# A third gated tile by whole products, and two modulation columns per weight in two more stages

## The edit

In the wide FFNs tile 2 is computed whole, from its own weight block (`f_third`, split into third_high and third_low, which lie where the output sums Y lie), by the new `third_block`; the seven-product tiles start at 3. The lists of work in `wide_first` of ScalarE and VectorE are reordered for it. In the stages "o" and ("m", 2) two modulation columns are loaded and reduced per weight instead of one. The layout of the weights on the host is cut accordingly.

```diff
--- before.py
+++ after.py
@@ -78,6 +78,8 @@
         self.extra = self.four and not wide
 
         self.halves = name == ("out", 3, 2)
+
+        self.two_columns = name == "o" or name == ("m", 2) or name[0] in ("up", "dn")
 
 
 
@@ -151,7 +153,7 @@
 
 WIDE_FFN = (1, 3)
 
-WIDE_J, WIDE_Q = range(2, 22), range(16)
+WIDE_J, WIDE_Q = range(3, 22), range(16)
 
 WIDE_STEPS = [_x for _j in WIDE_J for _x in [("i", _j)] + [("o", _j - 4)] * (4 <= _j < 20)]
 
@@ -203,9 +205,10 @@
             i = 2 * l + f
             if i in WIDE_FFN:
                 add(("in", i, 0), [A["f_pair"][l, g] for g in range(2)], 8, 256)
+                add(("third", i), [A["f_third"][l]], 8, 256, raw=True, ring=False)
                 for what, n in WIDE_STEPS:
                     if what == "i":
-                        add(("wide", i, n), [A["f_wide"][l, n - 2]], 8, 256, raw=True, ring=False)
+                        add(("wide", i, n), [A["f_wide"][l, n - 3]], 8, 256, raw=True, ring=False)
                     else:
                         add(("piece", i, n), [A["f_piece"][l, n]], 4, 256, raw=True, ring=False)
             for q, nk in enumerate((8, 8, 6)):
@@ -314,6 +317,9 @@
         with nc.sbuf_tensor("HH", [128, 8, 512], F32R) as HH, nc.sbuf_tensor("HL", [128, 8, 512], F32R) as HL, \
                 nc.sbuf_tensor("YT", [128, 8, 512], F32) as YT:
             pass
+        with nc.sbuf_tensor("below_third", [128, 8192], F32), nc.sbuf_tensor("third_high", [128, 2048], F32R) as third_high, \
+                nc.sbuf_tensor("third_low", [128, 2048], F32R) as third_low:
+            pass
         with nc.sbuf_tensor("pair_high", [128, 2048], F32R) as pair_high, nc.sbuf_tensor("pair_low", [128, 2048], F32R) as pair_low:
             pass
         with nc.sbuf_tensor("below_rows", [128, 6144], F32), nc.sbuf_tensor("xrows", [128, 512], F32R) as xrows, \
@@ -634,7 +640,7 @@
                     sp.dma_start(big(14336, 2048), A["w_rg"]).then_inc(rg_landed, 16)
                 elif s.name not in ("cmp", "gr", "mk", "mv"):
                     mod()
-                    if s.name[0] in ("up", "dn"):
+                    if s.two_columns:
                         mod()
             for half in range(2):
                 for k in range(8):
@@ -1256,6 +1262,7 @@
 
                 if f == 1:
                     run(st_of[("in", i, 0)], XH, XL, xw(r))
+                    third_block(i)
                     for what, n in WIDE_STEPS:
                         (wide_block if what == "i" else wide_piece)(i, n)
                     pe.wait_ge(*at("gu", i, 20))
@@ -1273,6 +1280,18 @@
                     link(r, (r[0], r[1] + 1) if r[1] < 2 else (1, 0))
 
 
+            def third_block(i):
+
+                pe.wait_ge(*at("third_low", i))
+                for t in range(2):
+                    dst = wide_banks(2)[t]
+                    for k in range(8):
+                        cs = slice(256 * k + 128 * t, 256 * k + 128 * t + 128)
+                        mm(dst[:, :], third_high[:, cs], XH[:, k, :], start=k == 0, stop=False)
+                        mm(dst[:, :], third_high[:, cs], XL[:, k, :], start=False, stop=False)
+                        x = mm(dst[:, :], third_low[:, cs], XH[:, k, :], start=False, stop=k == 7)
+                    x.then_inc(*TE.up(("third", i, t)))
+
             def wide_block(i, j):
 
                 chain, side = wide_banks(j)
@@ -1290,13 +1309,14 @@
                     y.then_inc(*TE.up(("product", i, j, n), *names))
 
                 def of_t(a):
-                    if j == 2:
+                    if j == WIDE_J[0]:
                         pe.wait_ge(*at("t_low", i, a))
                     return t_split[a]
 
                 last = j == WIDE_J[-1]
                 if j >= 4:
                     pe.wait_ge(*at("gu", i, j - 2))
+                if j >= 5:
                     pe.wait_ge(*at("gate_sum", i, j - 2))
                 product(1, "A11", (XH[:, 0:4, 0:256], XL[:, 0:4, 0:256]), chain[:, 0:256], True)
                 product(5, "S1", of_t(1), side[:, 256:512], True)
@@ -1930,7 +1950,7 @@
                     act.wait_ge(*at("unit_sum", i, j, unit))
                 first = st_of[("in", i, 0)].split[1]
                 of = {"A11": 2, "S1": 5, "S2": 6, "S4": 3, "A22": 4}[unit]
-                act.wait_ge(*(at("product", i, j - 1, of) if j > 2 else at("split_free", first - 1 + WIDE_HOMES[unit][0])))
+                act.wait_ge(*(at("product", i, j - 1, of) if j > WIDE_J[0] else at("split_free", first - 1 + WIDE_HOMES[unit][0])))
                 actf(wide_home(i, unit, n)[0], wide_raw(i, j, unit, n), ACT.Copy).then_inc(*AC.up(("unit_high", i, j, unit)))
 
             def piece_split(i, q, t):
@@ -1964,22 +1984,34 @@
                     act.wait_ge(*at("t_raw", i, a))
                     actf(t_split[a][0], t_raw[a], ACT.Copy).then_inc(*AC.up(("t_high", i, a)))
 
+                def silu(n, mark, bank, *free):
+                    act.wait_ge(*at(*mark))
+                    if n >= 2:
+                        act.wait_ge(*at("hl", i, n - 2))
+                    actf(gate_tile(n)[:, :], bank[:, :], ACT.Silu).then_inc(*AC.up(("silu", i, n), *free))
+
+                first, b = WIDE_J[0], st_of[("third", i)].b[0]
                 t_high(1)
                 t_high(3)
-                unit_high(i, 2, "A11", "A12")
+                unit_high(i, first, "A11", "A12")
                 t_high(2)
-                unit_high(i, 2, "S1")
-                unit_high(i, 2, "S2")
+                act.wait_ge(w_landed[b % 3], 16 * (b // 3 + 1))
+                act.wait_ge(*at("h_new", (l, 1), 7))
+                actf(third_high[:, :], wslots[b % 3][:, :], ACT.Copy).then_inc(*AC.up(("third_high", i)))
                 act.wait_ge(*at("xl", r, LOWS[7]))
                 t_high(4)
+                unit_high(i, first, "S1")
                 for n in range(2):
                     o = s.o[n][0]
-                    act.wait_ge(*at("mm", o))
-                    actf(tmps[n][:, :], banks[s.bank[o]][:, :], ACT.Silu).then_inc(*AC.up(("ev", o), ("silu", i, n)))
-                unit_high(i, 2, "S4", "S3")
-                unit_high(i, 2, "A22")
+                    silu(n, ("mm", o), banks[s.bank[o]], ("ev", o))
+                unit_high(i, first, "S2")
                 act.wait_ge(*at("gu", i, 0))
                 wide_high(i, 0)
+                act.wait_ge(*at("gu", i, 1))
+                wide_high(i, 1)
+                unit_high(i, first, "S4", "S3")
+                unit_high(i, first, "A22")
+                silu(2, ("third", i, 0), wide_banks(2)[0])
 
             def wide_cycle(i, j):
 
@@ -2950,26 +2982,32 @@
                     dve.wait_ge(*at("t_high", i, a))
                     tt(t_split[a][1], t_raw[a], t_split[a][0].bitcast(F32), ALU.subtract).then_inc(*DV.up(("t_low", i, a)))
 
-                def gate_up(n):
+                def gate_up(n, mark, bank, *free):
+                    dve.wait_ge(*at(*mark))
+                    dve.wait_ge(*at("silu", i, n))
+                    tt(gate_tile(n)[:, :], gate_tile(n)[:, :], bank[:, :], ALU.mult).then_inc(*DV.up(("gu", i, n), *free))
+
+                first, b = WIDE_J[0], st_of[("third", i)].b[0]
+                dve.wait_ge(*at("third_high", i))
+                tt(third_low[:, :], wslots[b % 3][:, :], third_high[:, :].bitcast(F32), ALU.subtract).then_inc(
+                    *DV.up(("third_low", i), ("w_free", b)))
+                early_sums(i, first)
+                unit_low(i, first, "A11", "A12")
+                t_low(1)
+                unit_low(i, first, "S1")
+                late_sums(i, first)
+                for n in range(2):
                     o = s.o[n][1]
-                    dve.wait_ge(*at("mm", o))
-                    dve.wait_ge(*at("silu", i, n))
-                    tt(tmps[n][:, :], tmps[n][:, :], banks[s.bank[o]][:, :], ALU.mult).then_inc(*DV.up(("ev", o), ("gu", i, n)))
-
-                early_sums(i, 2)
-                unit_low(i, 2, "A11", "A12")
-                t_low(1)
-                unit_low(i, 2, "S1")
-                late_sums(i, 2)
+                    gate_up(n, ("mm", o), banks[s.bank[o]], ("ev", o))
                 t_low(2)
-                unit_low(i, 2, "S2")
+                unit_low(i, first, "S2")
+                wide_low(i, 0)
                 t_low(3)
-                gate_up(0)
+                wide_low(i, 1)
                 t_low(4)
-                gate_up(1)
-                unit_low(i, 2, "S4", "S3")
-                unit_low(i, 2, "A22")
-                wide_low(i, 0)
+                unit_low(i, first, "S4", "S3")
+                unit_low(i, first, "A22")
+                gate_up(2, ("third", i, 1), wide_banks(2)[1])
 
             def wide_cycle(i, j):
 
@@ -3790,9 +3828,9 @@
     d["f_in"] = np.stack([_blocks(_order(f("ffn_w_in_2")[l, 0], gu), 256) for l in range(2)])
     pairs = [t for i in range(22) for t in (i, 22 + i)]
```

(6 more changed lines are left out.)

## The computation

```python
def swiglu(h, w_in, w_out):
    gate, up = jnp.split(h @ w_in, 2, axis=-1)      # w_in 1024 x 5632
    return (jax.nn.silu(gate) * up) @ w_out

mod = (jax.nn.silu(c) @ mod_w[l] + mod_b[l]).reshape(bsz, N_SUB, 3, D_MODEL)
...
x = post_add(x, swiglu(pre(x, 0), ffn_w_in[l, 0], ffn_w_out[l, 0]), 0, FFN_RES)
...
x = post_add(x, swiglu(pre(x, 2), ffn_w_in[l, 1], ffn_w_out[l, 1]), 2, FFN_RES)
```

## Where the time went without the edit

| | |
|---|---|
| median of 3 runs | 3418.5 us (3416.06 to 3419.27) |
| the profiled execution's own time | 3421.16 us |
| its span | 3419.3 us |
| PE busy | 3336.5 us (98%) |
| DVE busy | 1949.1 us (57%) |
| ACT busy | 1370.9 us (40%) |
| chain of waits, share of PE | 88% |
| low part of a 128x2048 weight on DVE (mean) | 2170 ns |
| high part of it on ACT (mean) | 1754 ns |
| one modulation column on DVE (mean of 144) | 1376 ns |

### Profiler output for the unedited kernel

The page is one execution under the profiler, slowest core; times in us unless marked ns, Lnnn a source line. Parts: engine busy times, 40 slices in busy tenths (PEclk is TensorE's granted clock), DMA queues, the critical chain, the costliest instruction groups (busy, mean ns, idle before and its releaser), DMA issues.

```text
span 3419.3 us, 43271 instructions
## 1 busy us (share of the span) xinstructions
PE 3336.5 (98%) x17661; PEld 2697.3 (79%) x17661; DVE 1949.1 (57%) x2767; ACT 1370.9 (40%) x2150; POOL 442.1 (13%) x343
## 2 busy tenths in 40 slices
PE   9999999999998999999999899999999999999998
PEld 6755477788887888888588899978888876878998
DVE  5555666465556535564334867665356533377775
ACT  3365456332223332224533555432323245245443
POOL 0100013122220100122011100020002210220001
PEclk9999999999999999999999999999999999999999
DMA  5412543335553334223032122333432321212232
GB/s 193 147 45 76 187 175 130 111 147 189 193 197 148 123 137 139 86 101 123 24 111 99 56 99 105 100 109 111 146 114 78 122 94 57 98 62 93 99 106 75
DMA packets 82262, 393.70 MB, mean 115 GB/s; under 512 B 8976, under 2 KB 19856, under 8 KB 51088
## 3 DMA queue, kind: packets, MB, share of 16 engines
q1 hardware_dynamic: 69936, 370.41, 30.5%
q10 hardware_dynamic: 12128, 20.52, 1.7%
HBM read 372.02 MB, written 18.87 MB: 114 GB/s over the span
## 4 chain that ended last, share of the span: by engine, by line
PE 88%; DVE 6%; ACT 3%; issue 2%; DMA 1%; POOL 0%; SPq 0%; ACTq 0%; DVEq 0%; POOLq 0%
PE pb L807 16%; PE pb L809 16%; PE pb L808 16%; PE pb L1287 4%; PE pb L1289 4%; PE pb L1288 4%; PE pb L708 2%; PE pb L775 2%; PE pb L1327 2%; PE pb L1328 2%; PE pb L776 2%; PE pb L1329 2%; PE pb L783 2%; PE pb L1009 1%; PE pb L1027 1%
## 5 line engine op out<-in xcount | busy, mean ns | idle before, releaser
L2374 DVE TENSOR_TENSOR wl<-w,wh 128x2048 fp32r<-128x2048 f32 (+2 forms) x207 | 449.1, 2170 | 599.2 <-ACT wh L1548 598.8
L807 PE MATMUL pb<-XH,wh 128*128 128x512 f32 (+1 forms) x1848 | 735.5, 398 | 2.3 <-DVE wl L2374 1.6
L809 PE MATMUL pb<-XH,wl 128*128 128x512 f32 (+1 forms) x1848 | 721.2, 390 | 0.0
L808 PE MATMUL pb<-XL,wh 128*128 128x512 f32 (+1 forms) x1848 | 720.7, 390 | 0.0
L1548 ACT ACTIVATE wh<-w 128x2048 fp32r<-128x2048 f32 (+2 forms) x207 | 363.0, 1754 | 225.8 <-PE pb L809 134.5
L807 PEld LDWEIGHTS pb<-XH,wh 128*128 128x128 f32 (+1 forms) x1848 | 346.2, 187 | 82.8 <-issue 8.2
L808 PEld LDWEIGHTS pb<-XL,wh 128*128 128x128 f32 (+1 forms) x1848 | 346.1, 187 | 76.8 <-issue 4.6
L809 PEld LDWEIGHTS pb<-XH,wl 128*128 128x128 f32 (+1 forms) x1848 | 345.4, 187 | 75.8
L2361 DVE CUSTOM_DVE_ANT_0 mreg<-mreg,pr 128x1024 f32<-128x1024 f32 x144 | 195.9, 1376 | 56.1 <-DMA mreg<-in_mod_w 55.8
L807 PE MATMUL pb<-HH,wh 128*128 128x512 f32 x552 | 217.7, 394 | 0.6 <-DVE YT L3318 0.6
L809 PE MATMUL pb<-HH,wl 128*128 128x512 f32 x552 | 216.4, 392 | 0.0
(11 more groups left out here) (581 smaller groups left out, 6533.0 us busy)
## 6 DMA issues: line engine op xcount, KB each, us to landing
mreg<-in_mod_w SPq DMA_DIRECT2D x144, 512.0 KB, 4.1
w<-in_f_in SPq DMA_DIRECT2D x44, 1024.0 KB, 4.9
w<-in_f_wide SPq DMA_DIRECT2D x40, 1024.0 KB, 4.8
w<-in_w_up SPq DMA_DIRECT2D x16, 1024.0 KB, 5.8
w<-in_w_dn SPq DMA_DIRECT2D x16, 1024.0 KB, 6.0
w<-in_f_out SPq DMA_DIRECT2D x16, 1024.0 KB, 4.9
w<-in_m_g SPq DMA_DIRECT2D x16, 1024.0 KB, 4.8
w<-in_f_piece SPq DMA_DIRECT2D x32, 512.0 KB, 3.5
```

Of the source, the lines that this page charges most:

```text
L807: mm(dst, hi[:, cs], xh[:, k, :], start=k == 0, stop=False)
L808: mm(dst, hi[:, cs], xl[:, k, :], start=False, stop=False)
L809: x = mm(dst, lo[:, cs], xh[:, k, :], start=False, stop=fin)
L2374: tt(low[:, 0:s.cols], wslots[b % 3][:, 0:s.cols], h[:, 0:s.cols].bitcast(F32), ALU.subtract).then_inc(*DV.up(("lo", b), ("w_free", b)))
```

## Timing with the edit

The kernel now needs 0.86% less time.

The changed kernel takes 3388.67 us (median of 4 runs, 3383.82 to 3392.64) against 3417.65 us before (4 runs): ratio 0.9914, 95% interval 0.9901 to 0.9926, 29.0 us less. The profiled execution took 3392.64 us, its span is 3390.8 us (28.5 us less than the span before).

A forecast was written before the change was run, and what follows sets the result against it. TensorE, busy 98% of the span, was taken as the bound, so only its standstills could yield time. The first block's end (6.2 us) and two wide FFNs (17 us) summed to 23 us, 3395 us; predicted 3396 us, range 3389 to 3405.

The forecast's parts named there:

- both places: Where TensorE stands still: the end of the first block (6.2 us to gain) and each wide FFN's first seven-product tile (8.5 us).
- The step: Each wide FFN: a third tile done whole covers the 7.76 us wait; net 6.5 us plus 2.0 us of clock, 8.5 us.
- The extra work: Wide FFNs: the whole third tile takes 11.0 us in place of 9.8 us, put at 1.3 us more.
- the standstill: First seven-product tile of each wide FFN: TensorE waits 7.76 us for VectorE's queue; the third whole tile covers it.
- The half clock: Behind the wide FFN wait: granted clock 0.78, 77 matmuls in 11.38 us instead of 9.0; 2.0 us goes without the gap.
- The rival named in the prediction: Wide FFNs: VectorE's longer queue moves the wait behind the third tile, 2.9 us longer; kernel up to 3427 us; slower 0.02.
- the new short wait in the first wide cycle: First wide cycle: some new short wait, for which the forecast leaned slightly above its sum, 3396 against 3395 us.
- The failed step: End of the first block: moving the last modulation columns earlier removes TensorE's 6.50 us reciprocal wait; 6.2 us net.
- the 0.3 us: Before the next norm: a second column stands ahead there and gives back 0.3 us of the first block's gain.

## Afterwards

### Why the prediction was right in its direction and too small in its size

**The direction and both places were right.** The time fell by 29.0 us (3417.65 to 3388.67 us), where about 22 us had been forecast (3396 us, 3389 to 3405). Both gains are time in which TensorE stood still or ran slowly. The new third tile as such is more work, 10.88 us instead of 10.07 us.

**The main cause is the third whole tile together with the new order of the lists, 19.2 us.** In each of the two wide FFNs (those computed by seven products of quarters) TensorE stood 7.76 us in its first seven-product tile, because the copy of the first product waited for the end of VectorE's list. With this part of the change alone and the columns untouched the kernel took 3399.5 us against 3416.4 us, and the stretch from the end of the first four tiles to the first output piece fell from 40.6 to 31.0 us in both FFNs. The prediction had said 8.5 us for each; it is 9.6 us. The step was right, and two of its terms were mis-sized. The extra work costs 0.8 us and not 1.3 us (48 matmuls of 512 columns 0.227 us apart, against two seven-product tiles in 20.15 us). And the standstill cost more than the wait that the profile shows: with two products of 24 matmuls done, which take 2.9 us, the third began 10.97 us after the first, so 8.1 us were lost.

**The prediction gave all of it to the tile, and a part is the order.** With the new order of ScalarE's and VectorE's lists alone, and no third whole tile, the kernel gained 6.6 us (3409.7 against 3416.4 us), the stretches fell by 3.7 and 4.1 us, and 3.7 us of wait remained in the first wide FFN and 4.3 us in the second. So the order is not enough. Whether the tile would be enough without the new order was not tested.

**The half clock was called rightly.** After the wait the granted clock was 0.78 over 11.38 us, and 2.0 us were taken for it. With TensorE kept busy in the gap by matmuls whose results nobody uses, the wait unchanged, the clock stayed at 1.00 and the stretch fell by 2.2 us each time. The Trainium skill, in "TensorE: Matmul & The Clock Gate", part 1, "What's actually happening", says that the clock in front of the array is halved or full by how busy TensorE has lately been. By that rule the filling should have kept it up, and this case's trace agrees (0.78 without it, 1.00 with it).

**The rival named in the prediction did not come.** It was that VectorE's longer list only pushes the wait behind the third tile. VectorE was busy 10.83 of the tile's 10.90 us, and tiles 3 and 4 ran without a gap. So the new short wait in the first wide cycle, for which the forecast was set 1 us above its sum, did not come either.

**The failed step is the end of the first block.** The prediction put its whole gain there at the 6.50 us that TensorE waited for VectorE's reciprocal, less 0.3 us for a second column ahead of a norm: 6.2 us. Between the two profiles the stretch from the sums before the last tile to the first matmul of the second block fell by 8.9 us, from 27.0 to 18.1 us. With the columns moved alone it was 16.8 us, and the means of three traces with the columns moved and four without are 10.0 us apart. No run shows the 0.3 us: with the columns moved alone, TensorE has no wait up to that place that it had not before. The prediction looked at one wait and not at what else stood behind the same columns.

What it missed is for the most part a chain through the DMA queue: a column's load waits for its buffer, and the weight load issued behind it waits too, although its own slot is free. Through the split of that weight, its low part and the last sums into hT (the activations), which stand behind the low part on VectorE, it made TensorE wait 2.53 us for the squares of the norm (0.65 us are left after the change). This was tested by moving two columns only, so that none still has to be loaded ahead of the reciprocal, but the queue is held as before (two column loads until 1072.3 us, the weight load at 1072.4 us). The kernel took 3409.7 us, the reciprocal's wait was gone and 2.8 us of wait for the squares stayed.

The waits explain 6.50 + 2.53 - 0.65 = 8.4 of the 8.9 us. The other 0.6 us are what is left of two differences of the clock. Behind the last product the same small matmuls were 2.2 us quicker after the change: eight of those that spread the reciprocal took 1.17 us instead of 1.87 us, as the standstill of 6.50 us ahead of them is gone. Ahead of it the last tile's matmuls cost 1.6 us more, as some of them ran 0.43 us apart instead of 0.23. Such a slow passage is also in two traces of kernels with the columns left as they were, so it is not the columns' doing, and it makes this pair of profiles show less than the 10.0 us between the means. What the standstill costs in clock here was not tested by itself.

The Trainium skill, in "DMA: Bandwidth & Descriptors", "Anatomy of one DMA", says that a wait on a semaphore happens on the issuing sequencer before the transfer is dispatched. By that, loads that depend on nothing stand behind one that waits, and the timeline agrees (two column loads 12.5 us long, the weight load right behind them).

**What would have shown it.** The wait of 2.53 us stood in TensorE's waits at the same place. Asking what the 6.50 us wait shares its cause with would have added 1.9 us to the sum of 23 us, and the right sizes of the third tile's terms 2.2 us more. That is 27 of the 29 us; the remaining 2 us lie at the end of the first block too, by the means of the traces, and no run tells what they are. All three were to the same side. The range, whose low end lay 28.7 us under the time before, ended 0.3 us short, which is less than the spread of the executions (3383.82 to 3392.64 us); but a gain of 23 us lies outside the measured interval of 25 to 34 us.

**What stays open.** The two parts alone took 8.5 and 16.9 us off, the whole 29.0 us, and 32.8 us in a repetition on another chip than that of the parts. The stretches add up to 29.2 us, but the times of one kernel differ by up to 13 us between executions, so an effect of one part on the other of some 3 to 7 us is neither shown nor excluded. Nor is it shown how the 9.6 us of each wide FFN are shared between the third tile and the order of the lists.

### What to carry to other kernels

Where an engine waits, look at every wait around the place before pricing the cure, and follow each one back through the DMA queue too: work that is only in the way (here loads and reductions needed much later) can hold up two chains at once, and both come free together. Where TensorE waits for another engine's list of work, giving it work that is ready may cost only the difference in work; here 0.8 us of dearer products, with the lists reordered, covered 8.1 us of standstill, while reordering the lists alone gave back about 4 us. Add to a standstill of TensorE the slow stretch behind it, read from the granted clock.

### What the runs showed of the hardware

Thirty-two matmuls without use, put into a standstill of 7.76 us, made the kernel faster (0.9988, 0.9979 to 0.9997): TensorE's granted clock stayed at its upper level, and the next 11.38 us held 94 matmuls of 256 columns instead of 77.

One cause can show as different waits in two executions. The columns at the end of the first block appeared as 2.53 us and 6.50 us of waits in one trace and as 0.7 us and 8.1 us in another, where TensorE had come to the place later. A single wait is no steady measure. The sum of the two was 8.8 to 9.8 us in the four traces with the columns left as they were, and the stretch around them 26.4 to 28.7 us.
